# Three places for the split U blocks of the dense stage, made a block ahead, and seven places for gathered V rows

### What does this kernel compute?

```python
ids = i1 * N_KEYS + i2                      # 128 experts for each of 1024 tokens
g = jax.nn.softmax(best_s, axis=-1)
ue = u_tab[ids]
ve = v_tab[ids]
act = gelu(einsum('td,thkd->thk', xb, ue))  # exact gelu
w = g * act
return einsum('thk,thkd->td', w, ve)
```

### Which lines change?

`uh` and `ul` get three places of one block each in place of two; the third `ul` takes the address of the eighth place of `vring`, which goes from eight to seven. The steps that make uh(n+2) and ul(n+2) stand at the head of block n, before vh(n) and vl(n), and no longer at its end. ACT makes a high part once the matmuls of the block that had the place are done.

```diff
-VS = 8
+VS = 7
+USLOTS = 3
...
-            (16384, 20480, 24576, 28672, 32768, 74208, 78304, 131552))]
+            (16384, 20480, 24576, 28672, 32768, 74208, 78304))]
...
-        uh = at(HN + 24576, "uh", [P, 2, DK, P], F32R)
-        ul = at(MID + 82400, "ul", [P, 2, DK, P], F32R)
+        uh = [at(offset, f"uh{k}", [P, DK, P], F32R) for k, offset in enumerate((HN + 24576, HN + 28672, MID + 4096))]
+        ul = [at(MID + offset, f"ul{k}", [P, DK, P], F32R) for k, offset in enumerate((82400, 86496, 131552))]
...
-            def split_u(g, c):
-                act.wait_ge(u_in[c % 2], 16 * (g * (GC // 2) + c // 2 + 1))
-                nc.scalar.copy(uh[:, c % 2, :, :].rearrange("p k e -> p (k e)"), u_raw[:, c % 2, :]).then_inc(uh_ready, 1)
+            def split_u(n):
+                act.wait_ge(u_in[n % 2], 16 * (n // 2 + 1))
+                if n >= USLOTS:
+                    act.wait_ge(hp_ready, n - USLOTS + 1)
+                nc.scalar.copy(uh[n % USLOTS][:, :, :].rearrange("p k e -> p (k e)"), u_raw[:, n % 2, :]).then_inc(uh_ready, 1)
...
             def group(g, first=False, last=False):
-                if first:
-                    act.wait_ge(h1_ready, NB * PT)
-                else:
-                    act.wait_ge(op_ready, g * 8)
                 for c in range(GC):
                     n = g * GC + c
+                    if n + 2 < NKEY:
+                        split_u(n + 2)
+                    if c == 0 and first:
+                        act.wait_ge(h1_ready, NB * PT)
+                    elif c == 0:
+                        act.wait_ge(op_ready, g * 8)
                     act.wait_ge(v_in[c], 16 * (g + 1))
                     nc.scalar.copy(vh[:, c, :], v_raw[:, c % VR, :]).then_inc(vh_ready, 1)
...
-                    if c < 2:
-                        split_u(g, c + 2)
-                    elif not last:
-                        split_u(g + 1, c - 2)
...
-            def low_u(g, c):
-                n = g * GC + c
+            def low_u(n):
                 dve.wait_ge(uh_ready, n + 1)
-                nc.vector.tensor_tensor(ul[:, c % 2, :, :].rearrange("p k e -> p (k e)"), u_raw[:, c % 2, :],
-                                        uh[:, c % 2, :, :].rearrange("p k e -> p (k e)").bitcast(F32),
+                high = uh[n % USLOTS][:, :, :].rearrange("p k e -> p (k e)").bitcast(F32)
+                nc.vector.tensor_tensor(ul[n % USLOTS][:, :, :].rearrange("p k e -> p (k e)"), u_raw[:, n % 2, :], high,
                                         ALU.subtract).then_inc(ul_ready, 1)
...
                 for c in range(GC):
                     m = g * GC + c
+                    if m + 2 < NKEY:
+                        low_u(m + 2)
                     dve.wait_ge(vh_ready, m + 1)
                     nc.vector.tensor_tensor(vl[:, c, :], v_raw[:, c % VR, :], vh[:, c, :].bitcast(F32),
...
-                    if c < 2:
-                        low_u(g, c + 2)
-                    elif not last:
-                        low_u(g + 1, c - 2)
...
-                            last = mm(ps[:, c % 2, :], w[:, c % 2, k, :], xx[:, k, :],
+                            last = mm(ps[:, c % 2, :], w[n % USLOTS][:, k, :], xx[:, k, :],
```

More of the change, by code:

```diff
@@ L829, in _ @@
                         act.wait_ge(x_used, (NB - 1) * (QB - 1) + c + 1)
-                        split_u(0, c)
+                        split_u(c)
                 if Q % QB == QB - 1:
@@ L1285, in _ @@
                 dve.wait_ge(x_used, (NB - 1) * (QB - 1) + c + 1)
-                low_u(0, c)
+                low_u(c)
             dve.wait_ge(h1_ready, NB * PT)
```

### Where does the old version spend its time?

The page is one execution under the profiler, slowest core; times in us unless marked ns, Lnnn a source line. Parts: engine busy times, 40 slices in busy tenths (PEclk is TensorE's granted clock), DMA queues, the critical chain, the costliest instruction groups (busy, mean ns, idle before and its releaser), DMA issues.

```text
span 3064.8 us, 33748 instructions
## 1 busy us (share of the span) xinstructions
PE 2829.6 (92%) x12016; PEld 2158.9 (70%) x12016; DVE 2350.6 (77%) x3821; ACT 975.6 (32%) x1335; POOL 1602.2 (52%) x1235
## 2 busy tenths in 40 slices
PE   7999699999799999998799999999999999899998
PEld 3546544788588887887677777777777777677776
DVE  2787852578998889896587878778787878787886
ACT  2014232211256665663222222223131322222233
POOL 1999300110024556663466666666766666666640
PEclk9999599999899999999899999999999999999999
DMA  3111010212557999999887878787888878787883
GB/s 118 42 41 55 1 41 1 83 42 92 180 160 249 318 331 334 337 350 360 313 297 259 300 260 294 265 296 278 280 286 275 294 264 295 245 298 266 301 294 144
DMA packets 253976, 685.16 MB, mean 224 GB/s; under 512 B 31984, under 2 KB 97648, under 8 KB 248432
## 3 DMA queue, kind: packets, MB, share of 16 engines
q0 software_dynamic: 104448, 335.81, 32.1%
q1 hardware_dynamic: 83568, 313.65, 28.3%
q10 hardware_dynamic: 65792, 33.56, 3.8%
HBM read 611.60 MB, written 71.30 MB: 223 GB/s over the span
## 4 chain that ended last, share of the span: by engine, by line
PE 46%; DVE 29%; DMA 8%; issue 7%; another core or an unknown queue 4%; DVEq 3%; POOL 3%; ACT 1%; SPq 0%; ACTq 0%; POOLq 0%
PE ps L1627 17%; PE ps L1619 10%; DVE ps L1240 9%; DMA vring<-in_u_tab,idsA 6%; PE ps L1550 6%; DVE hnT L921 3%; PE ps L1478 3%; PE ps L1387 2%; DVE ul L1213 2%; PE ps L1592 2%; DVE lx L1087 2%; DVE vring L1257 2%; POOL vring L542 2%; DMA u_raw<-in_uT 1%
## 5 line engine op out<-in xcount | busy, mean ns | idle before, releaser
L554 POOL DMA_INDIRECT vring<-in_v_tab,idsA x512 | 559.7, 1093 | 438.6 <-DVE ps L1240 283.8
L1240 DVE SCALAR_TENSOR_TENSOR ps<-vring,hsel,ps 128x1024 f32<-128x1024 f32 x508 | 652.5, 1284 | 15.3 <-DVE ps L1240 0.5
L529 POOL DMA_INDIRECT hsel<-hidden,idsE x384 | 431.0, 1122 | 125.3 <-issue 110.2
L1619 PE MATMUL ps<-xh,uh 128*128 128x512 f32 x1024 | 417.8, 408 | 66.5 <-DVE ul L1213 47.3
L1627 PE MATMUL ps<-vh,wh 128*128 128x512 f32 x1024 | 404.4, 395 | 28.7 <-DVE wl L1307 26.5
L1619 PE MATMUL ps<-xh,ul 128*128 128x512 f32 x1024 | 414.2, 404 | 10.0 <-issue 9.5
L1619 PE MATMUL ps<-xl,uh 128*128 128x512 f32 x1024 | 411.3, 402 | 10.7 <-issue 10.7
L1627 PE MATMUL ps<-vh,wl 128*128 128x512 f32 x1024 | 406.4, 397 | 0.7 <-issue 0.7
L1627 PE MATMUL ps<-vl,wh 128*128 128x512 f32 x1024 | 405.1, 396 | 0.0
L1318 DVE TENSOR_TENSOR acc<-acc,ps 128x512 f32<-128x512 f32 x256 | 175.1, 684 | 265.0 <-remote 140.4
L859 ACT CAST vh<-v_raw 128x1024 fp32r<-128x1024 f32 x128 | 133.8, 1045 | 734.7 <-remote 584.6
(11 more groups left out here) (188 smaller groups left out, 5008.2 us busy)
## 6 DMA issues: line engine op xcount, KB each, us to landing
xraw<-in_uX SPq DMA_DIRECT2D x128, 512.0 KB
u_raw<-in_uT SPq DMA_DIRECT2D x128, 512.0 KB
v_raw<-in_v_tab SPq DMA_DIRECT2D x128, 512.0 KB
gates<-gbuf ACTq DMA_DIRECT2D x16, 2048.0 KB
gt<-gates SPq DMA_DIRECT2D x32, 1024.0 KB
hidden<-hst SPq DMA_DIRECT2D x93, 256.0 KB
wqbuf<-in_w_q SPq DMA_DIRECT2D x16, 512.0 KB, 3.6
vring<-in_v_tab,idsA POOLq DMA_INDIRECT x512
```

The costliest lines, as they stand in the source:

```text
L529: nc.gpsimd.indirect_dma_start(out=hsel[:, n, k:k + 1], out_offset=None, in_=hidden_items, in_offset=bass.IndirectOffsetOnAxis(ap=idsE[:, ...
L554: nc.gpsimd.indirect_dma_start(out=vring[q % VS][:, :], out_offset=None, in_=v_rows, in_offset=bass.IndirectOffsetOnAxis(ap=idsA[:, n, k:k ...
L1240: nc.vector.scalar_tensor_tensor(out=bank2(6), in0=vring[slot][:, :], scalar=w, in1=bank2(6), op0=ALU.mult, op1=ALU.add).then_inc(cb_done, 1)
L1619: last = mm(ps[:, c % 2, :], w[:, c % 2, k, :], xx[:, k, :], start=k == 0 and w is uh and xx is xh[1], stop=k == DK - 1 and w is ul)
```

### How fast was the old version?

| | |
|---|---|
| time, median of 3 runs | 3057.31 us |
| the profiled execution's own time, its span | 3066.59 us, 3064.8 us |
| mean granted TensorE clock | 0.961 |
| PE busy | 2829.6 us (92%) |
| DVE busy | 2350.6 us (77%) |
| POOL busy | 1602.2 us (52%) |
| ACT busy | 975.6 us (32%) |
| 1700 to 2800 us, dense stage: DMA share | 0.78 to 0.83 |
| 2000 to 2100 us: PE, DVE busy | 91.57 us, 78.73 us |

### Did it help?

Run time went up by 10.2%.

| | before | after |
|---|---|---|
| time, median | 3056.8 us (8 runs, 3047.2 to 3059.9) | 3369.9 us (8 runs, 3356.6 to 3374.4) |
| ratio, 95% interval | | 1.1022 (1.1001 to 1.1042) |
| the profiled execution's own time, its span | 3066.59, 3064.8 us | 3368.55, 3366.7 us |
| DVE busy | 2350.6 us (77%) | 2358.5 us (70%) |
| PE busy | 2829.6 us (92%) | 2909.9 us (86%) |

The account below looks back on a forecast made before the run. The prediction took DVE's waits for late raw U loads to bound the dense stage: 93 x 4.3 = 400 us, less part of PE's 45 us wait for ul, +365 us, giving 3420 us, range 3220 to 3530.

Parts of the forecast that it names:

- the moment at which the raw U block is wanted: Dense stage: the change moves when raw U is wanted while loads keep their order; DVE would stand, 400 us in all.
- DVE would stand at the changes of block within a group: DVE before ul, between blocks of a group: three times in each of 31 groups, some 93; group's end hides the load.
- The size of one stand: DVE's wait before ul: 5.9 us, or 4.6 with two gathered rows; taken as 4.3 us for sooner loads, 93 times, 400 us.
- PE would stand behind DVE: PE in the dense stage: DVE's steps decide when it gets wl of the last block, so PE stands too.
- PE's wait for the U low part: PE's wait for ul, some 45 us over the dense stage: the change can remove it; part is taken off the loss.
- the forecast +365: Sum for the whole kernel: 400 us of DVE stands less part of the 45 us of PE's wait for ul.
- a ring of seven places in place of eight: Ring of gathered rows: the seventh place of the ring costs little beside DVE's stands; no size given.
- The way to a gain that the prediction named: U loads land within 2.5 us of hg, row and wl; DVE never stands, ul wait goes: about 3012 us; faster 0.06.

### Why was the prediction right?

The prediction gave 3420 us (3220 to 3530), slower; 3369.9 us was measured.

The main cause is that the raw U block lands too late for the new place of its cast and subtraction. SyncE issues the U load behind a V load, and that one is held until DVE has made the low part of an earlier V block. With the steps moved to the head of the block, only a few us lie between that moment and the one at which ACT and DVE, both in fixed order, want the U data (in one block of the changed kernel 3.8 us, from the end of vl at 2212.05 to the end of wl at 2215.83, while load and cast had ul wait until 2218.41, 6.4 us after vl). DVE stood 307.5 us longer before its U step than in the kernel before, in traces 301.9 us apart; the medians are 313 us apart. With SyncE's order alone changed, so that the U load no longer stands behind V, the changed kernel took 3023.7 us: 346 us less than without, and 33 us less than the kernel before.

Point by point:

- That the moment at which the raw U block is wanted, and not the third place or the ring, would decide: shown. With the three places and the ring of seven kept but the steps back at the block's end, the kernel took 3077.8 us.
- That DVE would stand at the changes of block within a group, three times in each of 31 groups, and not at the group's end: right; the trace has 92 of the 93 stands and none at a group's end. The size of one stand was the term that was off. I took 4.3 us each, 400 us; the growth measured is 307.5 us, 307.5 / 93 = 3.3 us each. The 4.3 us let a load land in about 6 us, a little under the 6.8 us of the block read in the trace of before. In the changed kernel it took 4.3 and 4.8 us in two blocks that follow each other, and 4.6 us in the median of the 83 loads between blocks of a group that ACT waited for from the third group on; the 32 such loads in the kernel before have 7.3 us. The DMA share of the stage was lower, 0.70 against 0.81 in the same 200 us:

Windows, kernel before (us, busy times of PE, PEld, DVE, ACT and POOL, granted clock, DMA share, GB/s):

```profile
2300.00:2500.00 200.00, 187.91 (x784) 148.14 (x783) 160.82 (x172) 50.99 (x68) 133.81 (x123) 0.98 0.81 283
```

Kernel after:

```profile
2300.00:2500.00 200.00, 166.18 (x662) 129.45 (x661) 134.40 (x141) 43.19 (x57) 101.48 (x101) 0.92 0.70 231
```

- That PE would stand behind DVE: right. PE's wait for the low part of the gated values, wl, went from 26.5 to 267.4 us. The prediction took some 35 us off the 400 for PE's wait for the U low part, put at 45 us in the stage. That wait went (47.3 to 0.7 us), but no gain is seen: at the same matmuls PE now waits 48.5 us for ACT's gelu, which comes behind the waiting cast. With 307.5 us in place of the 400 and the 35 taken off, the sum would be some +272 us (an estimate); the two misses go opposite ways, so that +313 lies as near to the forecast +365 as it does is in part luck.
- That a ring of seven places in place of eight costs little: right. The kernel before with that alone changed gave a ratio of 1.0017 (0.9997 to 1.0036).
- The way to a gain that the prediction named, loads that land in time and about 3012 us: that condition, made by the other load order, gave 3023.7 us. Of PE's wait for the U low part, 47.3 us, 31.3 came back as a wait for wl (26.5 to 57.8 us); by the order of the steps DVE now makes one more ul ahead of a group's last wl, which may be why. That leaves 16 us, about half of the 33 gained. The rest is not traced to one wait: between these two traces, whose spans lie 34.9 us apart, PE's idle time fell by 23.8 us in all and its busy time by 11.1 us.

What stays open: with the steps at the block's end the rest of the change still cost 0.74% (0.49 to 0.99), and the ring alone, at most 0.36%, does not account for all of it.

On the load's time the Trainium skill, "DMA: Bandwidth & Descriptors", section "Anatomy of one DMA — SWDGE (gpsimd) path", gives a fit of about 2.0 us and the bytes at 436 GB/s for one DMA that GpSimd issues; an estimate from it is 3.2 us for 512 KB. No run here times that case. The loads here are issued by SyncE and run beside gathers, and the three told of above took 4.3, 4.8 and 6.8 us; the measurement decides.

### What carries over to other kernels?

Before a step is moved ahead, look at the load that feeds it: when is it issued, behind what does it stand in its queue, and how long does it take to land in that stretch of the trace; a wait of the consumer for the load that is already there (22 us in 1250, here) is a sign that there is no room left. Where the loads of a queue wait their turn behind each other, as here, their order should be the order in which the data is wanted, and that changes with the order of the consumers: each of the two mixed pairings was slower here (3369.9 and 3124.8 us), and steps ahead with loads ahead was faster than both steps and loads as before (3023.7 against 3056.8). The third place bought nothing here while the raw data behind it came at the old time (3369.9 us with the steps ahead, 3077.8 us with them back); whether the gain with the loads ahead needs it was not tried.

### What did the runs show of the hardware?

The granted clock of the dense stage fell from 0.98 to 0.92 in the stretch above, and with the U loads early it is 0.97 to 1.00 again: the fall goes with PE's waits. After a wait of 5.77 us for wl, eight matmuls follow each other at 0.42 to 0.43 us, as at the lower of the clock's two levels (1.2 GHz); then the distance is 0.23 us again. PE of the kernel after:

```profile
2215.89 0.79 PE L1625 MATMUL ps<-vh,wh 128*128 128x512 f32 x1 [5.77 <-DVE wl L1309]
...
2218.62 0.63 PE L1625 MATMUL ps<-vh,wh 128*128 128x512 f32 x1
2219.04 0.63 PE L1625 MATMUL ps<-vl,wh 128*128 128x512 f32 x1
...
2219.76 0.39 PE L1625 MATMUL ps<-vh,wh 128*128 128x512 f32 x1
2219.99 0.39 PE L1625 MATMUL ps<-vl,wh 128*128 128x512 f32 x1
...
2223.22 0.50 PE L1625 MATMUL ps<-vh,wh 128*128 128x512 f32 x1 [1.22 <-DVE wl L1309]
```

In this group the slow matmuls after the 5.77 us cost nothing: they lie between the third and the last wl of the group, and PE still waited 1.22 us for the last one. The mean granted clock of the page, 0.961 before and 0.925 after, reads like a second cause of the 313 us. For the most part it is not one: adding up what the slow matmuls of the dense stage (0.3 to 0.6 us from one start to the next) took beyond 0.23 us, 59 of 116 us in the changed kernel lie ahead of a group's last wait for wl, where PE waits anyway. But 30 us lie behind that wait (6 in the kernel before) and 27 in the products with U (30 before), so up to some 21 us of the 313 may be the clock (an estimate from these sums); no run sets it apart.

The time that a 512 KB load takes to land went with what else was moving. The loads between blocks of a group that ACT waited for took 4.6 us in the median in the changed kernel and 7.3 us in the kernel before; while they ran, the DMA engines were busy 0.84 and 0.94 of the time and moved 271 and 332 GB/s (medians). The DMA share alone does not tell: it was 0.83 and 0.86 during the loads of 4.3 and 4.8 us, and 0.86 during the one of 6.8 us, which moved 264, 261 and 308 GB/s. In the changed kernel, too, the loads at a group's end took 6.5 us in the median, at 385 GB/s. Loads that ACT did not wait for are not among these, as the trace does not tell when they landed. The Trainium skill, "DMA: Bandwidth & Descriptors", section "Issuing engines are not separate DMA queues", says that transfers started by SyncE, ACT and POOL run on the same 16 DMA engines and interleave; these rows agree with that, but no run took the gathers away alone.
